# First-block attention slots: bias and maximum ahead of the convolution taps on VectorE, the pair's output copy right behind the exponentials on ScalarE

### Which function is being tuned?

```python
def sink_softmax(s, sink):
    m = jnp.maximum(jnp.max(s, -1, keepdims=True), sink)
    p = jnp.exp(s - m)
    return p / (jnp.sum(p, -1, keepdims=True) + jnp.exp(sink - m))

def conformer_conv(u, dw, db, g, b):
    val, gate = jnp.split(u, 2, axis=-1)
    h = val * jax.nn.sigmoid(gate)
    h = lax.conv_general_dilated(h, dw[:, None, :].astype(h.dtype), window_strides=(1,),
                                 padding=[(CONV_WIDTH - 1, 0)],
                                 dimension_numbers=('NWC', 'WIO', 'NWC'),
                                 feature_group_count=CONV_CH) + db
    h = layer_norm(h, g, b)
    return jax.nn.silu(h)

def first_block(...):
    ...
    for i in range(DEPTH):                       # DEPTH = 2
        u = h @ w_in[i]                          # 272 tokens x 1024, 3840 columns
        ...
        y_attn = sliding_window_attention(q, k, v, sinks[i], rel_bias) @ w_attn_proj[i]
        y_conv = conformer_conv(u[..., V_END:GLU_END], ...) @ w_conv_proj[i]
        mix = (jax.nn.sigmoid(u[..., GLU_END:GA_END]) * y_attn
               + jax.nn.sigmoid(u[..., GA_END:GC_END]) * y_conv) @ w_out[i]
        ...
```

### Which lines change?

In VectorE's slot t the order was: `normalised(t-1)`, `low`, the taps, `biased(t)`. It becomes: `low`, `biased(t)`, the taps, `normalised(t)`. In ScalarE's slot t the order was: `high`, `products`, gates out, then within `slot(t)` the AO copy (t = 7, 11, 15, 19), the copy of turned blocks, the exponentials. It becomes: `high`, gates out, the copy of turned blocks, the exponentials, the AO copy (t = 6, 10, 14, 18), and then `products`. The same instructions are executed; TensorE's and GpSimd's programs are as they were.

```diff
@@ ScalarE, first_attention
                 def slot(t):
                     if t == 0:
                         values()
-                    if t >= 7 and t % 4 == 3:
-                        it = (t - 7) // 4
-                        act.wait_ge(s_pv, a.unit0 + 4 * (it + 1))
-                        act.activation(AO[:, it, a.lo:a.hi], PS[7][:, a.lo:a.hi], ACT.Copy).then_inc(s_ao, 1)
                     if 0 <= t - 2 < SLOTS:
                         copy_turned(t - 2)
                     if t < SLOTS:
                         exps(t)
+                    if t >= 6 and t % 4 == 2:
+                        it = (t - 6) // 4
+                        act.wait_ge(s_pv, a.unit0 + 4 * (it + 1))
+                        act.activation(AO[:, it, a.lo:a.hi], PS[7][:, a.lo:a.hi], ACT.Copy).then_inc(s_ao, 1)
@@ ScalarE, the win stage
                 def rounded_out():
-                    slot(SLOTS + 3)
+                    slot(SLOTS + 2)
...
                     if t:
                         high(*slot_piece(p, t))
-                    products(i, c0, n, *((min(lo + 2, hi), hi) if h else (lo, min(lo + 2, hi))))
                     if t and h == 0:
                         gates_out(s - 1)
                     slot(t)
+                    products(i, c0, n, *((min(lo + 2, hi), hi) if h else (lo, min(lo + 2, hi))))
@@ VectorE, the win stage
                     if t:
-                        normalised(t - 1)
                         low(*slot_piece(p, t))
+                    biased(t)
                     conv(i, c0, n, *((min(lo + 2, hi), hi) if h else (lo, min(lo + 2, hi))))
-                    biased(t)
-                normalised(SLOTS - 1)
+                    normalised(t)
                 low(*slot_piece(p, SLOTS))
```

### What does the profiler show before the change?

The page is one execution under the profiler, slowest core; times in us unless marked ns, Lnnn a source line. Parts: engine busy times, 40 slices in busy tenths (PEclk is TensorE's granted clock), DMA queues, the critical chain, the costliest instruction groups (busy, mean ns, idle before and its releaser), DMA issues.

```text
span 3414.8 us, 64652 instructions
## 1 busy us (share of the span) xinstructions
PE 3210.7 (94%) x26434; PEld 3042.6 (89%) x26434; DVE 2006.4 (59%) x3184; ACT 1625.0 (48%) x2799; POOL 542.1 (16%) x661
## 2 busy tenths in 40 slices
PE   7789997789999999999999999999999999988898
PEld 7679997689999999999999996799999999975898
DVE  6865558655555555667357735583467535765554
ACT  5555445544444444445245535453355424544444
POOL 2400005600000000123001502260013200130000
PEclk9899999899999999999999999999999999989999
DMA  6223543457778877555345531243455435530352
GB/s 245 88 100 129 187 154 119 143 198 275 278 277 298 303 290 266 197 192 198 105 159 187 205 124 34 96 161 106 153 192 187 146 122 190 181 122 0 112 185 99
DMA packets 106059, 580.69 MB, mean 170 GB/s; under 512 B 17105, under 2 KB 29521, under 8 KB 52858
## 3 DMA queue, kind: packets, MB, share of 16 engines
q1 hardware_dynamic: 89376, 489.54, 40.8%
q0 software_dynamic: 13568, 84.91, 7.1%
q10 hardware_dynamic: 2842, 2.34, 0.2%
HBM read 575.08 MB, written 11.04 MB: 172 GB/s over the span
## 4 chain that ended last, share of the span: by engine, by line
PE 82%; DVE 9%; ACT 5%; POOL 2%; issue 2%; DMA 1%; ACTq 0%; SPq 0%; POOLq 0%; DVEq 0%
PE PS L994 73%; DVE CONV L2105 3%; DVE WL L1788 2%; PE PS L1249 2%; PE PS L1035 2%; PE PS L1228 2%; POOL TMP L902 1%; ACT WH L1367 1%; PE PS L1238 1%; PE PS L1137 1%; ACT PT L1614 0%; PE PS L1143 0%; DVE NMX L2019 0%; DMA RAW<-in_w_in 0%; DVE RSTD L1807 0%
## 5 line engine op out<-in xcount | busy, mean ns | idle before, releaser
L1788 DVE TENSOR_TENSOR WL<-RAW,WH 128x1024 fp32r<-128x1024 f32 (+1 forms) x1018 | 1161.5, 1143 | 895.7 <-ACT WH L1367 888.9
L994 PE MATMUL PS<-UH,WH 128*128 128x256 f32 (+1 forms) x5536 | 1544.6, 285 | 54.8 <-DVE UL L1824 23.7
L994 PE MATMUL PS<-UL,WH 128*128 128x256 f32 (+1 forms) x5536 | 1530.3, 283 | 0.0
L994 PE MATMUL PS<-UH,WL 128*128 128x256 f32 (+1 forms) x5536 | 1529.7, 282 | 0.0
L1367 ACT ACTIVATE WH<-RAW 128x1024 fp32r<-128x1024 f32 (+1 forms) x1018 | 985.4, 969 | 933.4 <-PE PS L994 924.8
L994 PEld LDWEIGHTS PS<-UH,WH 128*128 128x128 f32 x5536 | 1047.7, 192 | 78.9 <-issue 67.0
L994 PEld LDWEIGHTS PS<-UL,WH 128*128 128x128 f32 x5536 | 1044.8, 191 | 0.5
L994 PEld LDWEIGHTS PS<-UH,WL 128*128 128x128 f32 x5536 | 1044.7, 191 | 0.0
L994 PE MATMUL PS<-HIDH,WH 128*128 128x256 f32 (+1 forms) x2112 | 549.2, 280 | 0.0
L994 PE MATMUL PS<-HIDH,WL 128*128 128x256 f32 (+1 forms) x2112 | 545.9, 279 | 0.0
L994 PE MATMUL PS<-HIDL,WH 128*128 128x256 f32 (+1 forms) x2112 | 545.7, 279 | 0.0
(11 more groups left out here) (211 smaller groups left out, 2471.1 us busy)
## 6 DMA issues: line engine op xcount, KB each, us to landing
RAW<-in_w_gu SPq DMA_DIRECT2D x255, 1024.0 KB, 5.0
RAW<-in_w_dn SPq DMA_DIRECT2D x168, 704.0 KB, 4.1
MRAW<-in_w_mod POOLq DMA_DIRECT2D x36, 1024.0 KB, 5.7
TMP<-in_w_mod POOLq DMA_DIRECT2D x36, 1024.0 KB, 7.2
RAW<-in_w_in SPq DMA_DIRECT2D x30, 1024.0 KB, 5.7
RAW<-in_w_na SPq DMA_DIRECT2D x20, 1024.0 KB, 5.0
RAW<-in_w_o SPq DMA_DIRECT2D x12, 1024.0 KB, 4.9
RAW<-in_w_proj SPq DMA_DIRECT2D x8, 1024.0 KB, 4.9
```

Source lines behind the costliest of these rows:

```text
L994: last = pe.matmul(ps[:, a:b], w, m[:, a:b], start=first and a == 0, stop=final and b == n)
L1788: dve.tensor_tensor(WL[slot][:, 0:hi - lo], RAW[:, p.raw(s), lo:hi], WH[slot][:, 0:hi - lo].bitcast(F32), ALU.subtract).then_inc(s_lo, 1)
```

### What were the times without the change?

| | |
|---|---|
| time, median of 3 runs | 3410.2 us (3407.2 to 3412.0) |
| profiled execution: its own time / its span | 3416.47 us / 3414.8 us |
| busy over the span: PE, PEld, DVE, ACT, POOL | 94%, 89%, 59%, 48%, 16% |
| mean granted TensorE clock, share of full | 0.971 |
| slots of layer 0, 85 to 185 us: DVE busy | 81.44 of 100 us |
| slots of layer 0, 85 to 185 us: PE busy | 74.25 of 100 us |
| slots of layer 0, 85 to 185 us: ACT busy | 54.01 of 100 us |

### What was predicted before the run?

VectorE, not TensorE, was taken to set the slots' pace. Hidden waits gain 26.5 us; about 5 us more wait for WH, less about 2 us, leaves net some 23 us: 3388 us, range 3380 to 3400.

### Did it help?

The kernel now needs 1.0% less time.

| | before | after |
|---|---|---|
| time, median | 3410.9 us (7 runs, 3407.2 to 3436.9) | 3376.2 us (7 runs, 3362.7 to 3394.0) |
| ratio, 95% interval | | 0.9895 [0.9862, 0.9928] |
| profiled execution: time / span | 3416.47 / 3414.8 us | 3362.73 / 3361.0 us |
| right behind the slots: VectorE starts to subtract the mean in the convolution's layer norm (DVE L1802), layer 0 | 193.7 us | 173.6 us |
| the same, layer 1 | 642.3 us | 605.4 us |

The account below looks back on a forecast made before the run.

Parts of the forecast that it names:

- What bounds the slots: Slots of layer 0: VectorE sets the pace, busy 81.44 of 100 us; TensorE's 14.7 us of AO-copy waits are slack.
- The hidden wait: VectorE's slots, both layers: taps cover its wait for the exponentials, except in slot 15; gain 15.8 + 12.4 - 1.7 = 26.5 us.
- The length of the taps: VectorE's odd slots: the taps, taken as 1.94 us, cover the 0.83 us wait for the exponentials.
- What is given back: VectorE waits some 0.3 us more for WH in odd slots, about 5 us in 16; even slots lose about 2 us of wait.
- The way to the other side: VectorE's `biased` waits for TensorE's scores some 1.5 us in each of 32 slots: 48 us against 26, giving about 3430 us.

### Why was the prediction right in kind and too small?

**What bounds the slots: right for the kernel before.** I said that VectorE sets their pace and that TensorE's idle time for the AO copy (ScalarE's copy of a finished pair of heads; 14.7 us in layer 0) is slack. With only the AO copy put back to its old place in the changed kernel the slots ended 1.6 us later in layer 0 and, counted from the kernel's start, 1.1 us later in layer 1, and the kernel took 3373.6 us (ratio 0.9868) against 3376.2 for the full change (0.9895). In the changed kernel VectorE no longer sets the pace alone: in odd slots it waits for ScalarE.

**The hidden wait: right, term for term.** I expected 26.5 us of VectorE's waits for the exponentials to go in both layers, as the taps now stand under them. They went from 15.8 + 12.4 = 28.2 us to 1.2 + 0.8 = 2.0 us, so 26.2 us.

**The length of the taps: the step that failed.** I took the 1.94 us of a pair of taps as a property of the instruction and moved it unchanged. It was the length of taps that run beside GpSimd's adds; alone a pair takes 0.91 us. In the kernel before, ScalarE made the products and released the adds just as VectorE came to its taps, so that nearly every tap met an add. The new order starts them at different times. In the changed kernel the taps of the slots take 22.5 + 22.1 us instead of 43.8 + 42.0, so 41.2 us less. The adds now meet the normalising (the sums of the denominators and the scaling), which takes 31.8 us instead of 17.2 in both layers, and some of the subtractions for the low part of a weight piece (`low`), 47.1 us instead of 42.8. Net of these the collisions cost 41.2 - 14.6 - 4.3 = 22.3 us less, and the prediction had nothing for it. That the adds are the cause was shown by cutting them to one column in the kernel before, with every order as it was: the taps fell from 0.97 to 0.50 us and the kernel to 3359.9 us.

The Trainium skill states in SBUF — State Buffer, section Who interferes with whom, that a VectorE instruction with two inputs in SBUF contends with a GpSimd instruction that reads SBUF, and that the pair of ports that they share is an exclusive lock. The trace agrees on who is slowed: the taps (both tensor inputs in SBUF) took 0.91 us for two without adds and 1.92 us beside them, the small sums of the denominators 0.22 and 0.82 us, and the bias sum, with one input in PSUM, kept its 0.43 us inside the adds. It agrees less with strict turns: four taps and four adds side by side took 3.74 and 4.13 us, about 1 us for one of each, while the two alone, one after the other, would take some 1.2 us (an estimate from the shortest pairs in these timelines, 0.91 us for two taps and 1.50 us for two adds). The scaling has one tensor input and one column of factors, and is slowed as well: 12.5 us in the slots of layer 0 of the changed kernel, and 6.4 us with the adds cut.

**What is given back: right in kind, too small.** I had the longer wait for WH (the weight piece that ScalarE rounds, behind the products now) at 5 us less 2, so 3 us net. It was 9.1 + 11.0 = 20.1 us instead of 1.6 + 3.6 = 5.2, so 14.9 us. This is mostly the same error again: I set ScalarE's chain (exponentials, products, rounding, about 3.0 us) against 2.7 us of taps and normalising in an odd slot, and with the taps at 0.91 us VectorE arrives that much earlier and waits 1.02 us. The 2 us that I let go in even slots did not go either: in layer 1 VectorE still waits some 0.3 us behind each.

**The sum.** By the waits and lengths of the trace -26.2 - 22.3 + 14.9 = -33.6 us; the slots end 36.9 us sooner, and the rest, about 3 us, is partly the last pair of taps, which stands in another group (in layer 0 1.9 us before and 0.9 after), and otherwise not split up. The medians differ by 34.7 us. Forecast were 22.

**What caused the outcome.** VectorE's new order, nothing of ScalarE's. With VectorE's order changed and ScalarE's program left alone the kernel took 3364.7 us, ratio 0.9881 [0.9852, 0.9911], against 0.9895 [0.9862, 0.9928] for the full change. In its slots of layer 0 14.6 us of waits for the exponentials are gone and the taps are 13.5 us shorter, while three small groups that now meet adds (the minimum, the sums of the denominators, the scaling) are 7.9 us longer; the slots as a whole are about 22 us shorter. So by the lengths in this trace the hidden wait is the larger part and fewer collisions the smaller; no run measured either part of this gain by itself. Moving the products alone gave nothing (3413.8 us, ratio 1.0021): with VectorE's old order the products then stood between the exponentials and the rounding that VectorE waits for (10.2 us more of that wait in layer 0), and the adds landed on the scaling and on `low` (11.5 us more). On top of VectorE's new order they trade shorter taps for a longer wait at par (with the products put back 3374.2 us, ratio 0.9883).

**The two parts can't be added.** With the adds cut to one column in both kernels, so that no tap is slowed, the full change was worth nothing (3359.9 us without it, 3366.8 with it): the 14.7 us of waits for the exponentials in layer 0 turned into 16.1 us of wait for WH, as the loop through ScalarE's products and rounding then sets the pace. VectorE's order alone with the adds cut was not run, so what the hidden wait would be worth there with the products first stays open.

**The way to the other side did not come.** I feared that the earlier bias and maximum would wait for TensorE's scores, some 48 us in all. VectorE's wait for the scores does not appear in the changed kernel. With the AO copy put back it showed once, with 1.7 us, and with VectorE's order alone once, with 0.6 us.

### What carries over to other kernels?

Before an instruction's mean is moved to a new place in a sum, compare it with the shortest instruction of the same line (here 471 ns against a median of 962), and look in the timeline at what the neighbours do while it runs: if VectorE instructions with both inputs in SBUF take twice their usual time whenever GpSimd works, the order of a third engine that releases GpSimd's work is part of their price. Hiding a wait in a loop of several engines is worth the whole wait only as long as no other path of the loop is as long; add up the new path (here maximum, exponentials, products, rounding, `low`) with the short durations, not the contended ones. Where two engines' orders are changed together, time each alone: here one gave all and the other, as far as it was timed alone, nothing.

### What did the runs show of the hardware?

- GpSimd's adds and VectorE's taps slow each other. Four taps took 1.72 us with no add beside them, 3.74 us beside four adds; GpSimd's add of 272 columns took 1.03 us beside the taps (4.13 us for four), 0.83 us (1.66 us for two) where VectorE mostly waited for ScalarE, and 0.75 us (1.50 us for two) in the kernel with VectorE's order alone, beside two small sums and two scalings. How long an add takes wholly alone no run shows.
- Small instructions pay most for their length. Two sums over one column took 0.22 us alone and 0.82 us when an add began beside them; two scalings of a block 0.43 us alone and up to 1.48 us beside adds. A long one need not pay: a `low` of 128x1024 in the middle of four adds took 1.21 us, against 1.22 us on average with the adds cut. An in-place bias sum on PSUM was not slowed (0.43 us).
- The program behind the slots, which no kernel here changes, took between 1703 and 1723 us from trace to trace (first to last start of one VectorE line). That scatter, half as large as the change's effect, is why the positions of landmarks in the trace say more on the slots than single times. TensorE's busy time in that stretch varied with it, from 1632.4 to 1653.1 us, and its idle time by less than 2 us; why is open.
